# The masked maximum of the attention scores taken as a minimum of the negated, scaled scores

**Profiler page.** How to read it: one execution, slowest core, us unless ns; L and a number is a source line. 1 busy time by engine, 2 the same in 40 slices (tenths; PEclk the granted TensorE clock), 3 DMA queues, 4 the chain that set the end, 5 groups by cost and what they waited for, 6 DMA issues and landing times.

```text
span 692.3 us, 9120 instructions
## 1 busy us (share of the span) xinstructions
PE 548.5 (79%) x3223; PEld 357.0 (52%) x3223; DVE 319.6 (46%) x778; ACT 183.1 (26%) x341; POOL 189.1 (27%) x219
## 2 busy tenths in 40 slices
PE   1738999999999977699994595887979998787800
PEld 1327864477665733377783463554545564454400
DVE  2195445468999679963667020211212221111227
ACT  4151234321334656543322110110101111111132
POOL 1061533032533014900000541222223332322205
PEclk9869999999999989899995598999999999999965
DMA  8991200347563069440119299999999999999362
GB/s 360 377 325 33 95 29 0 121 148 278 177 249 122 1 260 421 171 132 2 62 40 382 63 322 378 392 395 387 380 393 410 387 369 380 396 399 403 126 250 121
DMA packets 40706, 168.48 MB, mean 243 GB/s; under 512 B 11796, under 2 KB 11828, under 8 KB 25312
## 3 DMA queue, kind: packets, MB, share of 16 engines
q1 hardware_dynamic: 35120, 159.56, 61.4%
q0 software_dynamic: 5408, 8.48, 3.8%
q10 hardware_dynamic: 144, 0.00, 0.0%
HBM read 163.73 MB, written 12.67 MB: 255 GB/s over the span
## 4 chain that ended last, share of the span: by engine, by line
PE 44%; DMA 26%; DVE 20%; issue 4%; ACT 3%; POOL 1%; SPq 1%; POOLq 0%; DVEq 0%; ACTq 0%
DMA region_w<-in_w_up_dram 20%; PE ps L1095 10%; PE ps L1114 5%; PE ps L1029 4%; PE ps L866 4%; DMA region_w<-in_w_ada_dram 4%; PE ps L860 3%; DVE region_m L1534 3%; PE ps L856 3%; DVE small L1531 3%; PE ps L839 3%; PE ps L902 2%; PE ps L1084 2%; DVE region_t L1590 2%; POOL split_w L430 1%
## 5 line engine op out<-in xcount | busy, mean ns | idle before, releaser
L1095 PE MATMUL ps<-region_w,region_y 128*64 128x256 f32 x960 | 123.1, 414 | 39.2 <-DMA region_w<-in_w_up_dram 37.6
L1095 PEld LDWEIGHTS ps<-region_w,region_y 128*64 128x64 f32 x960 | 81.3, 149 | 91.1 <-issue 64.1
L433 POOL TENSOR_TENSOR split_w<-region_w,split_w 128x512 fp32r<-128x512 f32 x40 | 53.2, 1362 | 108.2 <-ACT split_w L420 108.2
L1788 DVE COPY region_qk<-ps 128x128 f32<-128x128 f32 x32 | 9.3, 292 | 148.6 <-PE ps L1103 148.6
L725 POOL DMA_INDIRECT y_dram<-region_y,small x32 | 32.4, 1013 | 161.9 <-DVE region_y L1794 161.9
L1369 ACT ACTIVATE region_y<-ps 64x256 f32<-64x256 f32 x32 | 12.1, 378 | 195.5 <-PE ps L1095 195.5
L1114 PE MATMUL ps<-region_w,region_qk 128*64 128x512 f32 x240 | 58.1, 605 | 1.1 <-issue 1.1
L1794 DVE COPY region_y<-ps 128x512 f32<-128x512 f32 x32 | 22.1, 692 | 64.2 <-PE ps L1114 64.2
L866 PE MATMUL ps<-split_w 128*128 128x512 f32 x128 | 36.8, 416 | 5.5 <-POOL split_w L430 5.5
L856 PE MATMUL ps<-split_w 128*128 128x512 f32 x128 | 35.2, 419 | 5.7 <-ACT split_w L1206 5.7
L713 POOL DMA_INDIRECT region_t<-h_dram,small x32 | 31.6, 988 | 28.2 <-POOL small L710 28.2
(11 more groups left out here) (246 smaller groups left out, 904.1 us busy)
## 6 DMA issues: line engine op xcount, KB each, us to landing
region_w<-in_w_gate_dram SPq DMA_DIRECT2D x30, 1024.0 KB, 14.1
region_w<-in_w_up_dram SPq DMA_DIRECT2D x30, 1024.0 KB, 18.6
region_w<-in_w_down_dram SPq DMA_DIRECT2D x30, 1024.0 KB, 20.9
region_w<-in_w_ada_dram SPq DMA_DIRECT2D x16, 1024.0 KB, 4.8
region_w<-in_w_in_dram SPq DMA_DIRECT2D x6, 2048.0 KB, 8.9
region_w<-in_w_ada_dram SPq DMA_DIRECT2D x4, 2048.0 KB, 18.5
region_h<-in_w_out_dram SPq DMA_DIRECT2D x1, 4096.0 KB, 14.7
region_h<-y_dram SPq DMA_DIRECT2D x8, 512.0 KB, 6.8
```

What stands on the lines that cost most here:

```text
L433: eng.tensor_tensor(lo[:, row, :], raw(w)[:, row, :], hi[:, row, :], ALU.subtract).then_inc(pchain, 1)
L1095: last = pe.matmul(ps[2 + j % 2][CAP * m:CAP * m + CAP, 0:FE], xgT[:, j % 2, k, :], (w_g, w_u)[m][:, k * FE:(k + 1) * FE], start=(k == 0), ...
```

**Starting point.**

- median of three runs: 693.91 us (693.1 to 701.27)
- profiled execution: its time, its span: 694.08 us, 692.3 us
- PE busy: 548.5 us (79%)
- DVE busy: 319.6 us (46%)
- ACT busy: 183.1 us (26%)
- POOL busy: 189.1 us (27%)
- mean DMA rate: 243 GB/s
- attention loop in the trace: about 250 to 307 us

**Computes.**

```python
logits = jnp.einsum('bqhd,bqkhd->bhqk', q_b, k_sel).astype(jnp.float32) * (Dh ** -0.5)   # Dh = 64
logits = jnp.where(valid[:, None], logits, -jnp.inf)
p = jax.nn.softmax(logits, axis=-1).astype(v.dtype)
return jnp.einsum('bhqk,bqkhd->bqhd', p, v_sel)
...
mix = jnp.concatenate([y_attn, y_rnn], axis=-1) @ w_out[l]
x = x + gate1 * rms_norm(mix, g_post_mix[l])
...
y = hierarchical_moe(h2, ...)      # top-1 of 4 groups, top-2 of 8 experts in it
```

**Patch.** The scaled masked scores times -1/8 are written instead of the plain ones; their row minimum is already the bias that the exponential needs, and the exponential multiplies by -1. The operation on the maxima goes away with the VectorE wait before it. Each head now counts in the semaphore by itself, so the thresholds of its other waiters double, and the exponential of the first head no longer waits for the second head's maximum.

```diff
             def exps(i):
                 t, hp = PAIRS[i]
-                act.wait_ge(nmax_ready, i + 1)
                 if i >= 2:
                     act.wait_ge(prob_ready, i - 1)
                 for hh in range(2):
+                    act.wait_ge(nmax_ready, 2 * i + hh + 1)
                     p = prob[:, i % 3, hh, 0:P * (t + 1)]
                     q = 2 * (i % 2) + hh
-                    act.activation(p, p, ACT.Exp, bias=nmax[:, q:q + 1], scale=HD ** -0.5, accum_out=rsum[:, q:q + 1]).then_inc(exp_done, 1)
+                    act.activation(p, p, ACT.Exp, bias=nmax[:, q:q + 1], scale=-1.0, accum_out=rsum[:, q:q + 1]).then_inc(exp_done, 1)
...
                 for hh in range(2):
                     q = 2 * (i % 2) + hh
-                    tick(dve.tensor_tensor_reduce(prob[:, i % 3, hh, 0:P * (t + 1)], ps[2 * (i % 2) + hh][:, 0:P * (t + 1)], score[t],
-                                                  1.0, TAKEN, ALU.add, ALU.max, rmax[:, q:q + 1]))
-                settle()
-                q = 2 * (i % 2)
-                dve.tensor_scalar(nmax[:, q:q + 2], rmax[:, q:q + 2], -HD ** -0.5, None, ALU.mult).then_inc(nmax_ready, 1)
+                    dve.tensor_tensor_reduce(prob[:, i % 3, hh, 0:P * (t + 1)], ps[2 * (i % 2) + hh][:, 0:P * (t + 1)], score[t],
+                                             -HD ** -0.5, -TAKEN, ALU.add, ALU.min, nmax[:, q:q + 1]).then_inc(nmax_ready, 1)
...
-                    pe.wait_ge(nmax_ready, i - 1)
+                    pe.wait_ge(nmax_ready, 2 * (i - 1))
```

More of the change, by code:

```diff
@@ L211, in hybrid_block @@
         top8 = col(3 * 8).rearrange("p (t n) -> p t n", t=3)
-        rmax = col(4)
         nmax = col(4)
@@ L595, in _ @@
                 sp.dma_start(mod_rows[:, m, :], src).then_inc(rows_loaded, 16)
-            sp.wait_ge(nmax_ready, len(PAIRS))
+            sp.wait_ge(nmax_ready, 2 * len(PAIRS))
             sp.dma_start(w_router[:, :, 0:NG], a["w_router_group"][0].rearrange("(k p) n -> p k n", p=P)).then_inc(router_loaded, 16)
@@ L698, in _ @@
                 pool.sem_inc(lo_ready, 1)
-            pool.wait_ge(nmax_ready, len(PAIRS))
+            pool.wait_ge(nmax_ready, 2 * len(PAIRS))
             pool.iota(iota_e, pattern=[[1, NE]], base=0, channel_multiplier=0,
@@ L1044, in _ @@
                         pe.wait_ge(attn_out, 1)
-                        pe.wait_ge(nmax_ready, len(PAIRS) - 1)
+                        pe.wait_ge(nmax_ready, 2 * (len(PAIRS) - 1))
                     for part in (2 * (i - len(PAIRS)), 2 * (i - len(PAIRS)) + 1):
@@ L1051, in _ @@
                     values_mm(i - 3)
-            pe.wait_ge(nmax_ready, len(PAIRS))
+            pe.wait_ge(nmax_ready, 2 * len(PAIRS))
             for t in range(1, NT):
```

**Effect.** Run time went down by 0.71%.

Over 20 runs of each the median went from 694.88 to 689.90 us. Ratios here leave out the few runs that came out over 1.5% above the fastest of their kernel. The ratio after to before is 0.9929, with a 95% interval of 0.9902 to 0.9956: 4.9 us faster (0.0071 x 694.88), between 3.1 and 6.8. The change is small beside 2%, but clear of the noise. The profiled execution after took 690.12 us, its span 688.3 us, 4.0 us less than before.

A forecast was written before the change was run, and what follows sets the result against it. VectorE was taken to bound the attention loop. Scalings 5.6 us, waits about 1 us and earlier exponential 0.5 us, less up to 1 us moved to divisions, left about 6 us: 693.9 - 6 = 688 us, between 684.5 and 691.5.

The forecast's parts named there:

- VectorE sets the pace in the loop: Attention loop: the chain of waits runs through VectorE's maxima, scalings, divisions and copies until TensorE's output projection at about 302 us.
- The long scalings wait for GpSimd: Loop beside GpSimd's weight splitting: four scalings of 1.05 us or more, against mostly 0.17 us, wait for GpSimd's operation under way.
- 5.6 us of scalings on the chain: Attention loop: of 6.5 us of removed scalings, about 5.6 us lie on the chain; the last two or so lie beside it.
- about 1 us for the wait before each: Attention loop, between second maximum and scaling: removed waits add some 0.1 us a pair, about 1 us.
- up to 1 us that moves to the divisions: Attention loop: some waiting for GpSimd may move to the first division behind the removed scaling, costing up to 1 us in all.
- The earlier first exponential gives perhaps 0.5 us: Attention loop: first head's exponential starts one maximum earlier, helping only where the division waits for it; perhaps 0.5 us gained.
- All of it reaches the end: After the loop: projection, router and spare experts' weight loading wait for earlier work, so the gain of about 6 us reaches the end.
- The way to a slower end: GpSimd wait moves whole to the divisions, split exponentials delay ScalarE's copies and splits, projection starts later: about 696 us.

**Why the prediction was right, and where it was not.**

A gain of about 6 us, to 688 us, was forecast; 4.9 us were measured (689.90 us; 0.9929 of before, 0.9902 to 0.9956), inside the range of 684.5 to 691.5 us and on the side that was named. The main cause is the one that the forecast saw: the small scaling of two maxima stood in VectorE's queue, and in four turns of the loop, those beside GpSimd's splitting, it waited about a microsecond for GpSimd. A turn is the time from one pair's first masked maximum to the next pair's, and the loop's stretch, read from one trace of each kernel, runs from the first pair's to the sixteenth's; the change took it from 50.12 to 45.52 us. When this wait was taken away almost alone, by giving the scaling one input from PSUM and keeping the operation and all its semaphores, the stretch fell from 50.12 to 45.59 us, 4.53 us where the change brought 4.60, and the kernel to 0.9935 of before (0.9898 to 0.9972).

**VectorE sets the pace in the loop.** The runs bear this out: a scaling whose result nobody awaits, put back behind the new minimum, lengthened the stretch from 45.52 to 48.13 us. The kernel's total with it did not show this loss (0.9929 of before, 0.9890 to 0.9969); its interval is too wide to settle 2.6 us.

**The long scalings wait for GpSimd.** This was read from four scalings of 1.04 to 1.20 us among twelve of 0.17 us. One of them in the timeline of the kernel before (start, length in us, what):

```profile
283.25 5.07 POOL L695 TENSOR_TENSOR split_h<-region_h,split_w 128x512 fp32r<-128x512 f32 x4 [0.18 <-POOL split_h L695]
...
284.74 1.04 DVE L1642 TENSOR_SCALAR small<-small 128x2 f32<-128x2 f32 x1
...
285.88 2.66 DVE L1663 TENSOR_SCALAR region_t<-region_t,small 128x384 f32<-128x384 f32 x2
```

Four GpSimd operations in 5.07 us are about 1.27 us each, an estimate by which the second of them ended at about 285.79 us; the scaling ended at 285.78 us. With GpSimd's splitting held back until after the loop, all 16 took 0.168 to 0.171 us. The forecast set a division of 0.35 us against one of 1.41 us; the first was of 128x256 and the second of 128x384 elements, of which a pair takes 0.75 us with GpSimd held back and 2.66 us here. Which operations wait was not seen from the trace alone: a scaling with two inputs from SBUF was stretched as well, to 0.89 to 1.17 us in four turns, and one with one input from PSUM was not, 0.159 to 0.161 us. The Trainium skill's page "SBUF — State Buffer", section "Who interferes with whom", has this rule: VectorE contends with a GpSimd operation that reads SBUF when it has two inputs in SBUF, and with GpSimd when it runs in a two-port mode, which a tensor_scalar can do, and not with at most one SBUF input outside such modes. By that rule, the traces agree on all three forms, 1.04 to 1.20, 0.89 to 1.17 and 0.159 to 0.161 us; in which mode the plain scaling ran is shown by none of them.

**5.6 us of scalings on the chain, and about 1 us for the wait before each, less up to 1 us that moves to the divisions.** This part of the forecast comes to 5.6 us. The chain of waits held 11 of the 16 scalings, 5.7 us; five short ones lay beside it and not two, which changes the term little. With the scaling and the wait before it gone, and the first exponential still held until both heads' values are there, the loop's stretch was 44.62 us, 5.50 us less than before. Taken by that route the waiting for GpSimd is 4.53 us and the operation with its own wait 0.97 us (45.59 - 44.62). The shares depend on the route: with GpSimd's splitting held back until after the loop, the change is worth 2.57 us (41.70 to 39.13 us), 0.17 us a turn, and only the remaining 2.03 us come with GpSimd. They do not add like separate costs. In the kernel as it is, the operation's own 0.97 us lie almost wholly in the first nine turns (0.94 us), while the last six took 23.80 us with the operation free of waiting and 23.77 us without it. This fits a VectorE that has to wait for GpSimd there in any case, so that the operation's own time is hidden; it was not tested by itself. That 5.6 and 5.50 us lie so close is therefore in part luck, as the forecast added up costs that do not add.

**The earlier first exponential gives perhaps 0.5 us: this step failed.** With the first exponential again waiting for both heads, and nothing else changed, the stretch was 44.62 us instead of 45.52 us; the early release showed a loss of 0.90 us in the loop, not a gain. With it ScalarE came to its own weight splitting sooner, GpSimd, which waits for that, began while a pair of divisions was still under way, and this turn, the ninth, took 3.09 us; it took 3.10 us in the other trace with the early release and 2.09 to 2.20 us in four without. It is here that the waiting moved to the divisions, 21.8 us after against 19.5 us before; without the release they took 19.3 us. The forecast had allowed up to 1 us for that and tied it to the removed scaling. The 0.90 us is from one trace each; for the whole kernel the two measure 0.9929 and 0.9900 of before, with overlapping intervals. From a gain of 0.5 us to a loss of 0.90 us this term was off by 1.4 us, which the range of 7 us had room for.

**All of it reaches the end.** Nearly so, as far as the scatter lets one say. In the profiled executions the lead was 5.46 us at the projection (0.64 us of it older than the loop), 5.69 us at the first expert's matmul (389.21 to 383.52 us), 4.23 us at the last down projection (655.18 to 650.95 us) and 4.0 us in the span. The expert stage took 265.97 us before and 267.43 us after. It took 266.59 to 268.63 us in the six other traces, whose expert code is the same, so this 1.46 us cannot be laid to the change.

**The way to a slower end** was that the whole wait moves to the divisions and TensorE starts the projection later. Neither came: with the scaling's input in PSUM the divisions took 19.3 us, as good as before, while the scalings fell from 6.5 to 2.5 us; in the kernel after the divisions grew by 2.3 us, and the projection began 5.46 us earlier.

**What to carry to other kernels.**

A tiny operation can cost more by the wait it takes part in than by its own time: look for the same line with two durations (0.17 and 1.1 us here), see which engine was busy in the long cases, and count that line's long cases on the pacing engine's queue. If the operation must stay, an input from PSUM can take it out of the contention with GpSimd: that alone gave 4.53 of 4.60 us in this loop. Releasing a consumer earlier is not a gain by itself; see what the consumer does next and whom that starts.

**What the runs showed of the hardware that was not expected.**

VectorE's operation on 128x2 elements waited about as long for GpSimd with two SBUF inputs (0.89 to 1.17 us) as with one input in a plain scaling (1.04 to 1.20 us), while reciprocals of the same size in the same turns took 0.15 us. GpSimd's operations were hardly delayed in return: four of them took 4.95 to 5.39 us in the loop before and after, and 4.92 us with VectorE's loop over. The 20 operations by which GpSimd splits the weights and the recurrent branch's output, some 25 us of its time, cost the loop before 8.42 us when read against the same kernel with them held back until after the loop, though VectorE's loop uses no value of theirs.
